# Retention's result in another half of a buffer, and two evictions moved between exponentials, in a two-layer hybrid encoder

## What was changed

`ret_o` and `ret_s` move to the upper 1024 columns of the buffer of the projections' input. VectorE's wait for TensorE's turning of retention's result, ahead of the inverse, is taken out. In the memory attention TensorE turns head 0's probabilities ahead of the scores of heads 2 and 3, and ScalarE evicts the turned heads 0 and 1 after the exponentials of heads 0 and 2.

```diff
--- before.py
+++ after.py
@@ -274,8 +274,8 @@
         rot2 = m4[:, 1024:2048].rearrange("p (t k) -> p t k", t=TT)
         bqkT = m3[:, 0:1024].rearrange("p (c t) -> p c t", c=4)
         retS = xn[:, :, :].rearrange("p t (u k) -> p (t u) k", k=512)
-        ret_o = m4[:, 0:512]
-        ret_s = m4[:, 512:1024]
+        ret_o = front[:, 1024:1536]
+        ret_s = front[:, 1536:2048]
         diffT = m3[:, 1024:1536].rearrange("p (f t) -> p f t", f=2)
 
         units = lambda m: m.rearrange("p (u k) -> p u k", k=CHUNK)
@@ -822,6 +822,7 @@
                     if n == 0:
                         pe.wait_ge(mix.summed, 2 + own_memory)
                         sums_by_token(by_chunk(xnf), "v")
+                turn_probs(1, (0,))
                 for h in (2, 3):
                     memory_scores(h)
 
@@ -835,7 +836,7 @@
                                            start=kc == 0, stop=kc == 1)
                     end("a", mm, f"attT{h}")
 
-                turn_probs(1, (0, 1))
+                turn_probs(1, (1,))
                 weighted_values(0)
                 turn_probs(1, (2,))
                 weighted_values(1)
@@ -1242,7 +1243,6 @@
                 for d in range(2):
                     b = take()
                     taken(v.tensor_tensor(lT[:, 8 * d:8 * d + 8, :], b[:, :].rearrange("p (u k) -> p u k", u=8), lT[:, 8 * d:8 * d + 8, :], ALU.mult))
-                v.wait_ge(*filled["yB"])
                 for d in range(2):
                     o = invT[:, 8 * d:8 * d + 8, :]
                     own(v.tensor_tensor(o, lT[:, 8 * d:8 * d + 8, :], again(level[:, 0, d, :], 8), ALU.mult))
@@ -1677,6 +1677,10 @@
                 for h in range(3):
                     b = take()
                     taken(s.mul(memQ[:, 2 * h:2 * h + 2, :], b[:, :].rearrange("p (c t) -> p c t", c=2), 256 ** -0.5))
+                def turned_probs(h):
+                    b = take()
+                    taken(s.copy(probT[:, h].rearrange("p c q -> p (c q)"), b[:, :]))
+
                 for h in range(NH):
                     s.wait_ge(mix.maxed, NH + h + 1)
                     b = bank[(done["mem_scores"][1] - NH + h) % 4]
@@ -1688,17 +1692,13 @@
                     if h == 0:
                         b = take()
                         taken(s.mul(memQ[:, 6:8, :], b[:, :].rearrange("p (c t) -> p c t", c=2), 256 ** -0.5))
-
-                def turned_probs(h):
-                    b = take()
-                    taken(s.copy(probT[:, h].rearrange("p c q -> p (c q)"), b[:, :]))
+                    if h in (0, 2):
+                        turned_probs(h // 2)
 
                 def attended(h):
                     b = take()
                     taken(s.copy(attT[:, 2 * h:2 * h + 2, :], b[:, :].rearrange("p (c t) -> p c t", c=2)))
 
-                turned_probs(0)
-                turned_probs(1)
                 attended(0)
                 turned_probs(2)
                 attended(1)
```

## The program it belongs to

```python
def retention_mixer(q, k, v, gate, norm_g):
    ...
    o = jnp.swapaxes(o_f + o_b, 1, 2)
    mu = jnp.mean(o, axis=-1, keepdims=True)
    var = jnp.mean(jnp.square(o - mu), axis=-1, keepdims=True)
    o = ((o - mu) * lax.rsqrt(var + EPS)).reshape(b, s, h * dh) * norm_g.astype(F32)
    o = o * jax.nn.silu(gate.astype(F32))
    return o.astype(q.dtype)

def gated_delta_direction(q, k, v, g, beta):
    ...
    lmat = jnp.where(strict, jnp.einsum('bhnid,bhnjd->bhnij', k_beta, k) * decay, 0.0)
    ...
    sol = lax.linalg.triangular_solve(lmat + jnp.eye(c, dtype=F32), rhs, left_side=True, lower=True)

def memory_cross_attention(hq, m, w_q, w_k, w_v, w_o):
    ...
    scores = jnp.einsum('bshe,bmhe->bhsm', q, k).astype(F32) * (MEM_HEAD_DIM ** -0.5)
    p = jax.nn.softmax(scores, axis=-1).astype(v.dtype)
    o = jnp.einsum('bhsm,bmhe->bshe', p, v).reshape(b, s, D_MODEL)
    return o @ w_o

def reference(...):
    for l in range(DEPTH):
        ...
        x = x + jnp.concatenate([y_a, y_b, y_c, y_d], axis=-1) @ w_out[l]
        x = x + memory_cross_attention(rmsnorm(x, mem_q_norm_g[l]), rmsnorm(mem, mem_kv_norm_g[l]), ...)
        x = x + hierarchical_moe(rmsnorm(x, ffn_norm_g[l]), ...)
    return rmsnorm(x, final_norm_g)
```

## The kernel as it stood

| | |
|---|---|
| measured time, median of 3 | 1550.42 us |
| profiled execution: its own time / its span | 1552.91 us / 1551.1 us |
| TensorE matmuls busy | 1292.0 us (83%) |
| VectorE / ScalarE / GpSimd busy | 340.0 / 224.2 / 111.0 us |
| mean granted clock of TensorE | 0.923 of full speed |
| mean DMA rate over the span | 312 GB/s |

### One profiled run, no edit

One profiled execution on the slowest core, in us unless ns is written; L12 is line 12 of the kernel. 1 busy time (PEld: TensorE's weight loads), 2 busy tenths in 40 slices (PEclk: granted clock), 3 DMA queues, 4 the chain that ended last, 5 costly groups with the idle time before them and its releaser, 6 DMA issues.

```text
span 1551.1 us, 22543 instructions
## 1 busy us (share of the span) xinstructions
PE 1292.0 (83%) x9904; PEld 829.3 (53%) x9904; DVE 340.0 (22%) x800; ACT 224.2 (14%) x465; POOL 111.0 (7%) x83
## 2 busy tenths in 40 slices
PE   8999999999669696787689999999976757757767
PEld 7477888884326352343247668889632413314324
DVE  2264630121010110101113377410211101001012
ACT  2312211211000010000011042321111001100012
POOL 1400201000200000000002013400000000000000
PEclk9999999999789898899889999999999979979978
DMA  9633038547999999999998330295599999999995
GB/s 365 246 109 110 4 128 352 212 177 325 420 421 421 416 417 421 417 422 421 421 400 314 108 110 3 97 392 209 217 421 421 421 421 422 421 422 422 422 422 203
DMA packets 90054, 484.49 MB, mean 312 GB/s; under 512 B 4464, under 2 KB 4976, under 8 KB 40944
## 3 DMA queue, kind: packets, MB, share of 16 engines
q1 hardware_dynamic: 89968, 483.21, 76.9%
HBM read 482.15 MB, written 1.05 MB: 312 GB/s over the span
## 4 chain that ended last, share of the span: by engine, by line
PE 49%; issue 31%; DMA 16%; DVE 2%; SPq 1%; ACT 1%; PEldq 1%; PEld 0%; POOL 0%; POOLq 0%; DVEq 0%; ACTq 0%
PE bank L405 13%; DMA ring<-in_w_up 12%; PE bank L414 5%; PE bank L693 4%; DMA ring<-in_w_down 4%; PE bank L965 3%; PE bank L488 2%; PE bank L443 2%; PE bank L937 2%; PE bank L939 2%; PE bank L455 2%; PE bank L914 2%; PE bank L1004 2%; PE bank L834 1%; PE bank L511 1%
## 5 line engine op out<-in xcount | busy, mean ns | idle before, releaser
L965 PE MATMUL bank<-ring,const 128*32 128x512 f32 x1920 | 291.4, 765 | 199.2 <-DMA ring<-in_w_up 137.6
L965 PEld LDWEIGHTS bank<-ring,const 128*32 128x32 f32 x1920 | 78.4, 136 | 392.7 <-issue 392.7
L405 PE MATMUL bank<-front,ring 128*128 128x256 f32 x704 | 155.2, 380 | 0.0
L405 PEld LDWEIGHTS bank<-front,ring 128*128 128x128 f32 x704 | 133.4, 190 | 18.3 <-issue 1.0
L1458 DVE TENSOR_TENSOR small<-small,bank 128x512 f32<-128x512 f32 x16 | 11.0, 688 | 477.6 <-PE bank L965 477.6
L1463 DVE TENSOR_TENSOR xT<-xT,bank 128x512 f32<-128x512 f32 x64 | 44.0, 688 | 235.8 <-PE bank L1018 235.8
L414 PE MATMUL bank<-ring,front 128*128 128x512 f32 x192 | 83.8, 595 | 0.0
L996 PE MATMUL bank<-xT,const 128*128 128x256 f32 x320 | 73.4, 385 | 0.0
L914 PEld LDWEIGHTS bank<-const,xn 128*128 128x128 f32 x576 | 66.0, 192 | 10.9 <-issue 10.8
L996 PEld LDWEIGHTS bank<-xT,const 128*128 128x128 f32 x320 | 59.6, 190 | 20.7 <-issue 13.4
L1004 PE MATMUL bank<-ring,const 128*32 128x512 f32 x512 | 58.3, 595 | 12.5 <-ACT dsm L1745 12.5
(11 more groups left out here) (353 smaller groups left out, 1490.9 us busy)
## 6 DMA issues: line engine op xcount, KB each, us to landing
ring<-in_w_up SPq DMA_DIRECT2D x64, 2048.0 KB, 28.7
ring<-in_w_down SPq DMA_DIRECT2D x60, 2048.0 KB, 27.3
ring<-in_w_gate SPq DMA_DIRECT2D x56, 2048.0 KB, 29.2
ring<-in_w_in SPq DMA_DIRECT2D x10, 2048.0 KB, 15.6
ring<-in_w_out SPq DMA_DIRECT2D x4, 2048.0 KB, 7.8
ring<-in_mem_w_q SPq DMA_DIRECT2D x4, 2048.0 KB, 8.0
ring<-in_mem_w_o SPq DMA_DIRECT2D x4, 2048.0 KB, 23.5
ring<-in_w_down SPq DMA_DIRECT2D x8, 1024.0 KB, 22.5
```

What stands on the lines that cost most here:

```text
L405: mm = pe.matmul(b[:, q * T:(q + 1) * T], w[:, ch, (f + q) * P:(f + q + 1) * P], rhsT[:, ch, :], start=ch == 0, stop=ch == DC - 1)
L965: mm = pe.matmul(bank[3 + part][e * SLOTS:(e + 1) * SLOTS, :], xg[:, ch, e * SLOTS:(e + 1) * SLOTS], w[e // 2][:, e % 2, q * DE:(q + 1) * ...
```

## A guess before measuring

The experts' stream is paced by its DMAs, so the path up to the experts in each layer counts. 1.9 + 2 x 3.5 = 8.9 us, from 1550.4 to 1541.5 us, range 1537.5 to 1546.5.

## Measured

Run time went down by 0.7%.

The changed kernel takes 1540.89 us (median of 8 runs, 1538.07 to 1544.03) where the kernel before, in the same rounds, took 1552.32 us (1547.95 to 1556.57). The ratio is 0.993, 95% interval 0.9912 to 0.9948, or 8.1 to 13.7 us less.

What follows compares the result with a forecast made beforehand.

Steps and rivals of the forecast that it cites:

- both terms of the sum: Retention's end in layer 0, 1.9 us, and the memory attention, 3.5 us in each of the two layers.
- The forecast of nothing in layer 1: Retention in layer 1: no gain, as VectorE never waited there for the turning of retention's result.
- the strongest rival: Experts' stream: early loads stay bound to other releases, the lead is absorbed, delayed scores cost 0.44 us twice; end 1551.5 us.

## Afterwards

### Why the prediction was right, and which terms were small

**The main cause.** In each layer's memory attention ScalarE evicted the turned probabilities of heads 0 and 1 only after the last head's exponentials. TensorE stood 2.03 us for the first of these evictions and then worked at a low clock. With the evictions between the exponentials, the stretch from the second head's scores to the output projection takes 14.12 us in place of 17.83, in both layers: 2 x 3.71 = 7.4 us. The second cause is that retention's result no longer lies where the inverse is written, so that VectorE need not wait for it, which is worth 2.7 us in layer 0. Together they make 10.1 us of the 10.9 us that the ratio gives (8.1 to 13.7).

**Time, range and direction.** Forecast were 1541.5 us and a gain of 8.9 us. Measured were 1540.89 us and a ratio of 0.993 (0.9912 to 0.9948), a gain of 10.9 us. That the time came out within 0.6 us is in part luck: both terms of the sum were too small, by 1.2 us together, and the kernel before, taken at 1550.42 us from three runs, had a median of 1552.32 us beside the changed one.

**Memory attention: the mechanism was right, the size 0.2 us low.** The forecast was that with both evictions between the exponentials TensorE goes from the scores to the weighted values almost without a gap, and at full clock. I counted 3.6 us per layer and took 3.5, as small gaps might remain. It was 3.71: nothing had to be set aside for gaps, and a head's weighted values take 1.73 us and not 1.8. With the attention's part of the change alone, the kernel took 1544.93 us against 1550.8 (ratio 0.9956, 0.994 to 0.9971). What the 3.71 us are made of, the runs show one by one:

- 1.69 us was TensorE's clock after its stand of 2.03 us. With four matmuls without use in that stand, and nothing else changed, the weighted values started no earlier but ran at full clock, the stretch took 16.14 us, and the kernel was faster at 0.9984 (0.9973 to 0.9995).
- 1.72 us was the stand itself, as the difference to the next run. With only the two evictions moved ahead of the last exponentials on ScalarE, the stretch took 14.42 us; the first weighted values started 6.53 us after the scores began in place of 8.25, and the kernel was faster at 0.9967 (0.9955 to 0.9979).
- 0.30 us came with turning head 0 ahead of the last two heads' scores on TensorE, and evicting it after the first head's exponentials. The forecast had both sides of this move: the scores start 0.44 us later, and one turning less stands behind them.

In the profile before, the granted clock was 0.56 in the stretch of the first weighted values, that is mostly the lower of its two levels, 1.2 GHz, after TensorE had stood for 2.03 us; it was 1.00 in the same work when it had stood for 0.3 us or not at all. The Trainium skill, "TensorE: Matmul & The Clock Gate", Part 1, says of this that "the default state is throttled, and activity releases the throttle"; the run with four matmuls in the gap agrees (1.99 against 3.45 us for the same eight records). Layer 1's routing, told below, does not fit it as plainly: there the clock fell while the records show TensorE busy throughout.

**Retention: the mechanism was right, the term was undersized, 1.9 us where 2.7 were measured.** The forecast was that the inverse no longer waits for the turning of retention's result, and that GpSimd's factors, ready earlier, no longer hold TensorE's products with them. With this part alone the kernel took 1547.55 us against 1550.8 (ratio 0.9975, 0.9965 to 0.9985), and the stretch from the pooling matmuls to DeltaNet's state 39.63 us against 42.36. The missing 0.8 us has two places.

- About 0.5 us lies ahead of the products with GpSimd's factors. I put their start at 152.7 us for 154.59 before, with 1.15 us for each of the two inverse products ahead of them. With both inverses ready, these two began at 150.20 and ran back to back in 1.92 us, so that the next began at 152.12 in the changed kernel. Measured from the first pooling matmul (146.00 us before, 145.93 after), that is 6.19 us in place of 8.59, or 2.4 us earlier.
- 0.33 us lies in the products themselves. I took the first pair of GpSimd's factors as what holds them, but they are two products, and the second was held once more, until 155.81 us. From the start of the first to the end of both it took 2.20 us before (154.59 to 156.79) and 1.87 us after (152.12 to 153.99). In the kernel before TensorE's weight loads waited 0.21 us for GpSimd there:

```profile
155.81 1.01 PEld L693 LDWEIGHTS bank<-back,xn 64*64 64x64 f32 x32 [0.21 <-POOL xn L1849]
```

The forecast of nothing in layer 1 held: its mixer takes 193.0 us, as before (192.9).

**The experts' stream carries the lead.** It is paced by DMAs, and the strongest rival had it absorb what was won ahead of it, so that the kernel would end at 1551.5 us (its own terms, twice 0.44 us on 1550.4, add up to 1551.3). It does not. The lead was 6.5 us going into the experts of layer 0 and 6.4 us at layer 1's first projections (824.2 us before, 817.8 after). The stream's loads start earlier with it: the loads of `w_up` that TensorE later waits for were issued at 369.06 us before and at 362.55 after. Of some 1115 us that the issuing queue waited in the profile before, 985 ended with TensorE's progress. This is not exact in every profile. With the attention's part alone, the experts of layer 0 took 1.0 us longer than before (492.2 for 491.2 us), and with nine extra matmuls 1.8 us longer; why is not shown.

**What is not explained.** The profiled executions differ by 13.8 us, 3.7 us more than both parts make. Some 2.5 us of it lies in layer 1's routing, where TensorE was granted 0.56 to 0.75 of its clock in the profile before while it was busy throughout, and full clock after. With the attention's part alone this low clock was still there (0.71 and 0.61), and with retention's part alone too (0.52 and 0.80); with only the two evictions moved it was not, nor in the two profiles of the changed kernel. From what it follows stays open. The rest, 1.3 us, lies behind the first gathering of tokens in layer 1: from there to the end it took 456.9 us before and 455.6 after, and the eight profiles range from 455.2 to 457.0 us, the longest with the attention's part alone, whose attentions are as short as the changed kernel's.

### What to carry to other kernels

Where an engine works off a fixed list, look at what it does between the work that another engine is waiting for: with evictions of 0.6 us behind the last exponentials TensorE stood for 2 us, and lost nearly as much again (1.69 us) by the clock that followed. Price such a wait as the stand plus the slow work behind it. Where a removed wait feeds several products, follow the chain to the last of them, and price those ahead of it as they run when nothing holds them. Ahead of a stream paced by DMAs, check whether its loads are released by the engine that gets there sooner; here they were, and a lead of 6.5 us came out as 6.4.

### What the runs showed of the hardware that was not expected

A float32 matmul of 128x256 stands in the trace as two records: nine of them stand as 18 records (4.05 us in the timeline), and four as 8 (1.89 us).

Matmuls without use pay if they end before the wait does: four of them in a stand of 2.03 us left the start of the next work where it was (8.25 us behind the scores) and cut its time from 3.45 to 1.99 us; with nine it took 1.73 us but started 1.69 us later, and the kernel gained nothing (ratio 1.0003).

TensorE's clock can be low without a stand ahead of it: in the kernel with the attention's part alone it was granted 0.71 and 0.61 in the two stretches from 1075 to 1085 us, busy for 5.00 us of each 5.00, after five microseconds at 1.00.
